# Splitting both halves of the next expert's up-projection weights ahead of the turned gated rows, on ScalarE and on the vector engine

**Profiler page.** One profiled execution on the slowest core, in us unless ns is written; L12 is line 12 of the kernel. 1 busy time (PEld: TensorE's weight loads), 2 busy tenths in 40 slices (PEclk: granted clock), 3 DMA queues, 4 the chain that ended last, 5 costly groups with the idle time before them and its releaser, 6 DMA issues.

```text
span 1698.3 us, 26944 instructions
## 1 busy us (share of the span) xinstructions
PE 1510.4 (89%) x8005; PEld 1228.1 (72%) x8005; DVE 1188.8 (70%) x1748; ACT 876.2 (52%) x1153; POOL 815.9 (48%) x741
## 2 busy tenths in 40 slices
PE   7799788799989999989898989998999999999884
PEld 2688687688889999954446777777777777777762
DVE  2866687666676566536737888888888888888864
ACT  2423344334343232202216777777777777777760
POOL 1645275322214334400552666666666666666641
PEclk9999899999999999999999999999999999999997
DMA  9320100000035465453346989999998999999965
GB/s 327 103 99 3 38 1 1 1 1 1 1 90 158 138 223 145 141 195 113 135 162 222 322 268 312 305 328 337 345 340 309 339 337 333 318 331 332 342 191 198
DMA packets 127142, 334.76 MB, mean 197 GB/s; under 512 B 21188, under 2 KB 76616, under 8 KB 102344
## 3 DMA queue, kind: packets, MB, share of 16 engines
q1 hardware_dynamic: 104840, 289.10, 46.6%
q0 software_dynamic: 21440, 42.04, 10.2%
q10 hardware_dynamic: 784, 2.65, 0.4%
HBM read 317.56 MB, written 47.95 MB: 215 GB/s over the span
## 4 chain that ended last, share of the span: by engine, by line
PE 20%; DVE 11%; ACT 10%; issue 6%; ACTq 5%; DMA 2%; SPq 1%; DVEq 0%; POOL 0%; POOLq 0%
DVE e_w2lo L2459 9%; ACT e_w2hi L2384 8%; PE psum L2305 5%; ACTq L1973 4%; PE psum L2307 4%; PE psum L2306 4%; PE psum L1834 3%; PE psum L1696 2%; ACT e_ghi L2400 1%; PE psum L2332 1%; ACT e_whi L2015 1%; PE psum L2062 1%; DMA sums<-mem,si 1%; SPq L1809 0%; PE psum L1855 0%
## 5 line engine op out<-in xcount | busy, mean ns | idle before, releaser
L2434 DVE TENSOR_TENSOR e_wlo<-mem,e_whi 128x2048 fp32r<-128x2048 f32 x140 | 320.8, 2293 | 136.7 <-ACT e_whi L2015 136.5
L2015 ACT ACTIVATE e_whi<-mem 128x2048 fp32r (+1 forms) x140 | 268.3, 1917 | 46.1 <-issue 43.2
L2261 POOL TENSOR_TENSOR held<-nhalf 1x1 f32<-1x1 f32 x206 | 149.8, 727 | 224.3 <-ACT mem_h L2392 109.8
L2305 PE MATMUL psum<-e_whi,e_xhi 128*128 128x512 f32 x560 | 228.5, 408 | 2.9 <-DVE e_xlo L2442 2.9
L2306 PE MATMUL psum<-e_whi,e_xlo 128*128 128x512 f32 x560 | 222.0, 396 | 0.0
L2307 PE MATMUL psum<-e_wlo,e_xhi 128*128 128x512 f32 x560 | 221.6, 396 | 0.0
L2275 POOL DMA_INDIRECT mem<-h,gi x68 | 196.1, 2884 | 35.4 <-issue 35.4
L2305 PE MATMUL psum<-e_w2hi,e_ghi 128*128 128x512 f32 x280 | 116.2, 415 | 77.6 <-DVE e_w2lo L2459 77.6
L2459 DVE TENSOR_TENSOR e_w2lo<-mem,e_w2hi 128x2048 fp32r<-128x2048 f32 x70 | 160.0, 2285 | 5.0 <-ACT e_w2hi L2384 5.0
L1570 POOL TENSOR_TENSOR w_lo<-mem,w_hi 128x1024 fp32r<-128x1024 f32 x30 | 88.8, 2979 | 137.7 <-ACT w_hi L1507 137.7
L2384 ACT ACTIVATE e_w2hi<-mem 128x2048 fp32r x70 | 133.1, 1901 | 1.8 <-issue 1.8
(11 more groups left out here) (339 smaller groups left out, 3733.5 us busy)
## 6 DMA issues: line engine op xcount, KB each, us to landing
mem<-in_w_e SPq DMA_DIRECT2D x192, 1024.0 KB, 10.0
mem<-in_w_mod SPq DMA_DIRECT2D x24, 1024.0 KB, 11.0
mem<-in_w_in SPq DMA_DIRECT2D x16, 512.0 KB, 4.3
mem<-mod_rows SPq DMA_DIRECT2D x10, 512.0 KB, 8.1
sums<-mem SPq DMA_DIRECT2D x10, 512.0 KB, 5.4
mem<-sums SPq DMA_DIRECT2D x10, 512.0 KB, 6.2
mem<-in_x_sample SPq DMA_DIRECT2D x8, 512.0 KB, 12.1
mem<-in_w_in SPq DMA_DIRECT2D x2, 2048.0 KB, 8.3
```

The costliest lines, as they stand in the source:

```text
L2015: act.activation(wHi13[b][:, a].rearrange("p k n -> p (k n)"), raw, ACT.Copy).then_inc(se["h13"], 1)
L2261: pool.tensor_tensor(held[:, c:c + 1], nhalf[0:1, 0:1], nhalf[0:1, 0:1], ALU.add)
L2305: pe.matmul(out, xh, wh, start=first, stop=False)
L2434: dve.tensor_tensor(wLo13[b][:, a].rearrange("p k n -> p (k n)"), raw, wHi13[b][:, a].rearrange("p k n -> p (k n)").bitcast(F32), ALU.subt ...
```

**Old kernel.**

| | before |
|---|---|
| time, median of 3 runs (lowest to highest) | 1702.85 us (1699.28 to 1702.95) |
| the profiled execution: time / span | 1700.0 us / 1698.3 us |
| granted TensorE clock, mean | 0.978 |
| PE busy | 1510.4 us (89%) |
| PEld busy | 1228.1 us (72%) |
| DVE busy | 1188.8 us (70%) |
| ACT busy | 876.2 us (52%) |
| POOL busy | 815.9 us (48%) |

**Task.**

```python
def swiglu(x, w1, w3, w2):
    return (jax.nn.silu(x @ w1) * (x @ w3)) @ w2

def routed_experts(h, idx, w, w_e1, w_e3, w_e2):
    ...
    n_blocks = -(-n // EXPERT_BLOCK) + N_EXPERTS
    ...
    def run_block(args):
        xb, e = args
        return swiglu(xb, w_e1[e], w_e3[e], w_e2[e])

    yd = lax.map(run_block, (xd.reshape(n_blocks, EXPERT_BLOCK, d), blk_e)).reshape(n_rows, d)
    return jax.ops.segment_sum(yd * wd[:, None], td, num_segments=t)
```

**Change tried.** On ScalarE and on the vector engine the split of w3, `next_w13(1)`, stands one place earlier in the step's list: straight behind the split of w1 and ahead of the turned gated rows.

```diff
@@ -2409,8 +2409,8 @@
 
                 due(act, guard(0), take_x)
                 due(act, guard(-1), lambda: next_w13(0))
+                due(act, guard(-1), lambda: next_w13(1))
                 due(act, guard(1), take_g)
-                due(act, guard(-1), lambda: next_w13(1))
                 due(act, guard(1), split_w2)
                 due(act, guard(2), take_y)
                 due(act, guard(0), silu)
@@ -2468,8 +2468,8 @@
 
                 due(dve, guard(0), take_x)
                 due(dve, guard(-1), lambda: next_w13(0))
+                due(dve, guard(-1), lambda: next_w13(1))
                 due(dve, guard(1), low_g)
-                due(dve, guard(-1), lambda: next_w13(1))
                 due(dve, guard(1), split_w2)
                 due(dve, guard(0), product)
 
```

**Outcome.** The kernel now needs 1.4% less time.

The changed kernel takes 1677.59 us, the median of 4 runs (1675.52 to 1680.23), against 1701.07 us (1698.05 to 1702.95) for the kernel before, run with it. The ratio is 0.9864 with a 95% interval of 0.9842 to 0.9887: 23.5 us faster. The forecast was 1673 us, between 1663 and 1690.

What follows compares the result with a forecast made beforehand. ScalarE's wait for turned gated rows delays w3, hence w2's remainder and TensorE. Removing it saves 1.03 us over two periods, 0.51 us per block, 35 us over 68 blocks: 1668 us; with a DMA hold-back 1673 us, range 1663 to 1690.

Steps and rivals of the forecast that it cites:

- The old pace, 10.7 us per block: Expert loop before the change: blocks of 10.73 us, in which TensorE waits 1.05 us for the remainder of w2.
- the chain from the turned rows to the down product: From turned rows through the remainders to the next step's down product and the turn behind it; claimed to span two periods.
- 1.03 us: How much sooner the remainder of w2 ends after the block's rows are turned: 3.59 - 2.21 - 0.35 us.
- 0.51 us: Gain claimed for each of two periods, about half of 1.03 us; TensorE still waits 0.5 us.
- The new pace, 10.22 us per block: Period of the expert loop forecast after the change, at which the DMA engines would be nearly 0.99 busy.
- The hold-back for the DMA engines: A few microseconds added to 1668 us because landings come later and some blocks may wait for weights; gives 1673 us.
- The order alone: Gain in the expert loop before any hold-back: 35 us over 68 blocks, giving 1668 us.
- the 0.94: Busy share of the DMA engines before the change, at 340 GB/s; claimed to rise to nearly 0.99.
- The rival: Late loads stall ScalarE's split of w1 and all behind it; 0.2 us lost per block, 1716 us; slower: chance 0.04.

Runs made afterwards that it cites:

- the light load: The kernel before with only the first half of w2 loaded for every expert from the fourth on; 1708.64 us against 1701.95, ratio 1.0035.

**Why the prediction was right, and where its sum was off.**

The forecast was 1673 us, between 1663 and 1690; the changed kernel took 1677.59 us, against 1701.07 before.

**The main cause.** The kernel became 23.5 us faster because ScalarE no longer waits for the turned gated rows before it splits w3: between 1000 and 1600 us that wait fell from 56.4 us in 56 blocks to 3.1 us in 2. With ScalarE's order changed alone the kernel took 1683.45 us against 1701.95, 18.5 us less; with the vector engine's order changed alone it became 32.7 us slower (1732.25 against 1699.54).

**The old pace, 10.7 us per block: forecast with the right length, explained too loosely.** The prediction said that the chain from the turned rows to the down product spans two periods, so that 1.03 us less in it gives half, 0.51 us, per block. But the old pace was made by another loop, which closes within one block: gated rows turned, taken by ScalarE, w3 split behind them, remainder of w3, remainder of w2, down product, and the next gated rows turned behind that. Putting the 0.33 us of the small remainder into this loop (the vector engine's order alone) made the ordinary block 11.07 us and not 10.9, so in the old order a delay counted in full. The change does not shorten this loop, it opens it, since w3 no longer stands behind the gated rows. What sets the pace then is the chain of two blocks that the prediction described. That 0.51 us per block came out is owed to the length of this new chain and not to a halving in the old order.

**The new pace, 10.22 us per block: right.** Two blocks of the new chain are TensorE's 9.7 us of other work and 10.7 us from the turned rows to the down product (1105.00 to 1115.70 us in the trace after), 20.4 us together. Nothing fixes how the two share it, and the trace shows them alternate: 10.97 us and 9.44 us. With half of w2 left out of the loads from the fourth expert on, the loop ran at this pace from end to end, 10.17 us per block on the mean, and the kernel took 1662.28 us.

**The hold-back for the DMA engines: right in kind, too small.** Here is the term that was mis-sized. The order alone was put at 35 us, and about 5 us were held back because the DMA engines, 0.94 busy before, would have little left. Each against the fully loaded kernel before that was run with it, the changed kernel gained 39.7 us with half of w2 left out of the loads and 23.5 with the full load: 16 us are given back, not 5. In the traces it is 17.4 us of the loop (709.2 against 691.8 us). In the stretches concerned the split of w1 waits up to 2.9 us for its weights, 36.5 us in 19 waits in all, a block takes about 11 us, and from 1180 to 1255 us the engines are 0.96 busy at 337 GB/s. In two of these blocks the granted clock was 0.85 besides (from 1395.78 and from 1586.46 us; in the first TensorE had stood idle for 2.00 us), so a small part of the 16 us is the clock. The likely reason is a sum over one block: a fully loaded block at 10.2 us wants 3.15 MB of weights and about 0.6 MB of gathered and scattered rows (34.35 MB of such traffic for 57 blocks), 3.75 MB, or 367 GB/s. The best mean over 75 us that the changed kernel's loop shows is 353 GB/s with the DMA engines 0.98 busy, and over 200 us it is 342 GB/s at 0.96 (1106 to 1306 us); stretches of 1.9 us ran at up to 435 GB/s. The row of the 75 us, and the two kinds of traffic from 1000 to 1600 us (weights and other plain loads, then gathered and scattered rows: packets, MB, share of the 16 engines):

```profile
1296.00:1371.00 75.00, 70.05 (x338) 56.85 (x337) 62.41 (x51) 59.74 (x58) 64.77 (x53) 1.00 0.98 353
```
```profile
q1 hardware_dynamic: 22867, 166.57, 71.8%
q0 software_dynamic: 16454, 34.35, 23.4%
```

At 353 GB/s a fully loaded block takes 10.6 us, an estimate. The two kinds give the same: 2.59 us of all engines per MB of weights and 4.09 per MB of rows make 8.15 + 2.46 = 10.6 us of full engines for such a block, also an estimate. The three slots of raw weights hide the difference for a while, as do the six blocks of 70 that bring no new expert; then the weights are late for some blocks on end. The prediction took the 0.94 for a share with 6% left and did not work out the rate that a full block wants. The Trainium skill, "Perfetto Trace Analysis", Optimization Strategies, says that where the matrix engine is idle, the engines that block the critical path are the ones to work on; here the trace shows that in these stretches this is no longer ScalarE or the vector engine but the landing of weights.

**Why the kernel did not become slower.** The rival was that late weights would hold up ScalarE in every block, 1716 us. They did so in 19 waits over 57 blocks, and the blocks of these stretches took some 0.4 us more than at the old pace, while the others took 0.5 less on the mean. Where the signal of landed weights was held back further, the rival came true in kind: with SyncE's signals put behind its waits for free slots, most blocks took 11.2 us and the kernel 1710.42.

**What stays open.** Half of w2 left out shortens both the traffic and the landings, so it does not by itself say whether bytes or the way in which SyncE issues loads sets the limit. Waiting for w2's landing one round later changed nothing (1677.11 us), which speaks for bytes; the same was not tried for w1 and w3. That the same half load made the old order 6.7 us slower (1708.64 against 1701.95) goes back, in the traces, to slow reads of the block table on ScalarE, up to 1.2 us in place of 0.28, inside the loop that set its pace; why these reads were slow is not known.

**What to carry to other kernels.**

Where several engines run fixed lists over overlapping blocks, write down each closed chain with the number of blocks that it spans, and ask of a move whether it shortens the chain that sets the pace or opens it: after that the next chain decides, and a chain over two blocks may show as blocks that alternate. Put work whose inputs are long there ahead of work that waits for an engine of the same chain. And before a faster pace is forecast, divide the bytes of a full block by the new period and hold that against the highest mean rate seen, since a busy share of 0.94 does not tell how much is left.

**What the runs showed of the hardware.**

Loads of 1 MB took up to 17.9 us from issue to landing in stretches where the DMA engines were 0.96 busy, and issuing them sooner raised the median from 10.6 to 11.8 us with the rate all but unchanged (335 and 337 GB/s). Fewer bytes did not help the old order: with half of w2 left out, at 281 GB/s, the kernel before was 0.35% slower (1708.64 against 1701.95 us).

The read of an entry of the block table into a register took ScalarE 0.28 us at the median and up to 1.2 us. The timeline shows it only as idle time put down to issue; the chain of waits names it as a row of the engine's own queue. In the old order with the light load it stood in the loop that set the pace, and a block with a slow read took 11.1 to 11.9 us in place of 10.7. Behind one of them TensorE stood idle for 1.92 us and then ran for 4 us at a granted clock of 0.58, and the next block took 12.3 us.
